# Two column tiles of the first product moved from float32 steps in the delta rule to three-pass products ahead of it

## The chip, the cores and the metric

The kernel runs on one core of one Trainium2 chip. The metric is the device time of one execution in microseconds (us). The median of 3 runs of the kernel before is 1156.22 us (1155.82 to 1157.08).

## What is computed

One inference step of a streaming encoder layer for two groups of requests with the same weights: 512 frames of a new stream and 8 x 16 frames of running streams, 640 tokens of width 1024 in all. The layer begins with one product of the tokens with a wide weight matrix:

```
h = x @ w_in        # columns: DeltaNet q|k|v, decay and beta logits, output gate z,
                    # window attention q|k|v, memory attention q, three gates per channel
branch 1: gated DeltaNet (convolution of width 4 + SiLU on q|k|v, q and k normalised, chunked delta rule)
branch 2: sliding window attention;  branch 3: attention into 256 memory tokens
u = sum_b sigmoid(gate_b) * (branch_b @ w_branch[b]);  x = LN1(alpha*x + u @ w_o);  x = LN2(alpha*x + relu(x @ w_up)^2 @ w_down)
```

In the delta rule, each chunk of 128 tokens and each of 4 heads has a triangular system to solve (`triangular_solve` in the reference); then a scan over the chunks carries the state.

## The kernel before, in words

The 640 tokens lie along the columns, in two halves of 320. The first product without its gates has 26 column tiles of 128 columns each (12 of q, k and v, which are convolved; 4 of z; 4 + 1 + 1 + 4 of the two attentions). Each tile adds up over 8 blocks of the width 1024. They are made in two ways.

**In three passes.** `NPRE` tiles are computed first. Weights and tokens are split into a high part (a cast to float32r) and a low part (the rest), and each block is high x high, high x low, low x high, in two halves of 320 columns (`product3`, line 810): 48 matmuls a tile. Two weight slots alternate, so tiles go in pairs i with s = 0 and 1. For each tile SP loads 512 KB (`first_load`), ScalarE casts the high part (`first_high`, line 2183, after the product that last read the slot), GpSimd subtracts the low part (line 2758), TensorE multiplies, and VectorE (s = 0) or ScalarE (s = 1) copies the result from PSUM (`read_tile`, lines 1508 and 2201). Each engine's order of work is written out by hand. Through the last three pairs TensorE also makes the sums of squares of q and k (`norm`, line 876), of which ScalarE takes logarithm and exponential (`lengths`, line 2241; `inverse_lengths`, line 2248), and VectorE multiplies (`normalised`, line 1587).

**As float32 steps.** The other `NFILL` tiles are computed straight from float32, without parts, inside the delta rule: one step is one of the 8 blocks, a 128x512 matmul (line 927) and a 128x128 one (line 930), each of which leaves two records in the trace. Two further tiles' worth of such steps (16, line 906) belong to the keys and values of the memory tokens. The table `FILL_FIRST` says how many steps TensorE issues ahead of each stage of the delta rule (`fill_before`); `FILL_EACH` gives one to each `sel`.

The delta rule on TensorE, in order: for each of five groups of tokens the transposes `vtr` and `ktr` (line 954), `qk` and `kk` (line 948); then 15 selections `sel` (line 977); four transposes `xtr`; three levels, each of products `y`, products `x` and transposes `xt`; then the scan (`vn`, `ks`, `go`, `ds`, `on`). VectorE multiplies the results of `qk` and `kk` by decays (lines 1625, 1635), reduces the diagonal blocks (line 1641), adds up the selections (lines 1648, 1651), writes `XT` (line 1653) and adds each level (line 1662). ScalarE takes the exponentials of the decays, copies results (line 2314) and picks columns (line 2320). GpSimd masks blocks (line 2763). The PSUM banks 0 to 4 go round, and a stage waits until the result five stages back has been read.

Two things stand between the first product and the delta rule: TensorE waits for the copies of the last two tiles, and VectorE waits with `nbeg` (line 1604) for two exponentials that stand behind the last tile's copy in ScalarE's order (lines 2291, 2292).

Of the kernel before, what the change touches and what calls it, by code (L numbers as in the profile page):

```python
# [62 lines left out]
def pair_index(c, p):  # L63

    return p if c == 0 else NUNIT + PAIRS * (c - 1) + p
# [6 lines left out]
def factor_count(c, name, p):  # L72
    return NPRE + 2 + len(FACTORS) * pair_index(c, p) + FACTORS.index("S23" if name in ("S2", "S3") else name) + 1

# [94 lines left out]

NPRE = 20
NFILL = 26 - NPRE


def fill_plan():

    steps, ends, done = {}, [], 0
    for r, (stage, n) in enumerate(ROUNDS):
        if stage in FILL_FIRST and n in FILL_FIRST[stage]:  # L180
            k = FILL_FIRST[stage][n]
        else:
# [3 lines left out]
        while len(ends) < done // KT:  # L186
# [3 lines left out]


FILL_EACH = {"sel": 1}
FILL_FIRST = {"vtr": {0: 3, 1: 1, 2: 1, 3: 1, 4: 1}, "kk": {4: 2}, "sel": {0: 5}, "xtr": {0: 2},
              "y": {0: 4, 4: 4, 8: 3}, "x": {0: 2, 4: 2}, "xt": {4: 3},
              "vn": {0: 1, 1: 2, 3: 2, 4: 2}, "ks": {0: 1, 2: 2, 3: 2}, "go": {3: 1}, "on": {0: 1, 4: 1}, "ds": {3: 1}}
FILL_STEPS, FILL_END = fill_plan()

# [1 line left out]
def build(nc, xT, memT, w_h, w_ab, w_mem, w_piece, w_mix, w_tiles, conv_w, conv_s, dt_b, a_log, norm_w,  # L199
          sinks, sinks_row, ln1, ln2, s0, ckT, cvT, cv, cmkT, cmv, consts,  # L200
          o_y, o_ps, o_pconv, o_pk, o_pv, o_pm, o_ss, o_sconv, o_skT, o_svT):
    with ExitStack() as ctx:
# [12 lines left out]
        def sem(name):  # L215
            if name not in semaphores:
                semaphores[name] = ctx.enter_context(nc.semaphore(name))
            return semaphores[name]
# [13 lines left out]
        h3 = h_sb.rearrange("p (k t) -> p k t", k=HT)  # L232
# [277 lines left out]
        def halves_of(dst, b0, split):  # L510

            if not split:
                return [(dst[:, 0:HALF], ps[b0][:, 0:HALF]), (dst[:, HALF:TOK], ps[b0 + 1][:, 0:HALF])]
            prompt, streams = padded(dst)
            return [(prompt[:, 0:HALF], ps[b0][:, 0:HALF]), (prompt[:, HALF:NP], ps[b0 + 1][:, 0:NP - HALF]),
                    (streams, ps[b0 + 1][:, NP - HALF:HALF].rearrange("p (b s) -> p b s", b=NB))]
# [34 lines left out]
        def _(sp):  # L551
            def load(dst, src, name):
                sp.dma_start(dst, src).then_inc(sem(name), 16)
# [15 lines left out]
            def first_load(i):  # L569
                for s in range(2):  # L570
                    sp.wait_ge(sem("wa_high"), 2 * i + 1 + s)
                    sp.wait_ge(sem("wa_low"), 2 * i + 1 + s)
                    load(ring[:, s * 1024:(s + 1) * 1024], wtile(w_h, 2 * i + s), f"wa{s}_in")
# [5 lines left out]

            for i in range(2, NPRE // 2):  # L580
                first_load(i)
# [9 lines left out]
            def fill_load(f):  # L591
                if f == 1:
                    sp.wait_ge(sem("h_mm"), NPRE)
                if f >= 4:
                    sp.wait_ge(sem("fill_mm"), f - 3)
                load(fill_w[f % 4], w_h[NPRE + f], f"quarter{f % 4}_in")

            fill_load(0)
            sp.wait_ge(sem("wa_high"), NPRE + 2)
            sp.wait_ge(sem("wa_low"), NPRE + 2)  # L600
# [878 lines left out]
        def _(dve):  # L1479
            steps = [0]  # L1480

            def then_wait(ins):

                steps[0] += 1
                ins.then_inc(sem("dve_step"), 1)
                dve.wait_ge(sem("dve_step"), steps[0])
# [98 lines left out]
            def normalised(n):  # L1585
                dve.wait_ge(sem("norm_exp"), n + 1)
                dve.scalar_tensor_tensor(qkv3[:, n, :], qkv3[:, n, :], P ** -0.5 if n < H else 1.0, rn[n],
                                         ALU.mult, ALU.mult).then_inc(sem("qk_norm"), 1)
# [11 lines left out]
            read_tile(9, h3[:, 6, :], False)  # L1600
            for n in range(4, 8):
                normalised(n)
            dve.wait_ge(sem("ecol_out"), 4)
            then_wait(dve.scalar_tensor_tensor(nbeg, beta, -1.0, nbeg, ALU.mult, ALU.mult))

# [320 lines left out]
            x, t = gate_x, gate_sum_raw  # L1926
# [250 lines left out]
        def _(act):  # L2177
            def first_high(i, s, first=False):

                act.wait_ge(sem(f"wa{s}_in"), 16 * (i + 1))  # L2180
                if not first:
                    act.wait_ge(sem("h_mm"), 2 * i + (s - 1))
                act.copy(wa[s][0], ring[:, s * 1024:(s + 1) * 1024]).then_inc(sem("wa_high"), 1)  # L2183
# [14 lines left out]
            def read_tile(i, dst, split):  # L2198
                act.wait_ge(sem("h_mm"), 2 * i + 2)
                for d, b in halves_of(dst, 2, split):  # L2200
                    last = act.copy(d, b)
                last.then_inc(sem("h_out_a"), 1)
# [33 lines left out]
            def lengths(*ns):  # L2236

                for n in ns:
                    for j, c in enumerate((slice(0, NP), slice(NP, TOK))):
                        act.wait_ge(sem("norm_mm"), 2 * n + j + 1)  # L2240
                        act.activation(rn[n][:, c], norm_bank(2 * n + j)[:, 0:c.stop - c.start], ACT.Ln, bias=eps[:, 0:1]
                                       ).then_inc(sem("norm_out"), 1)

            def inverse_lengths(*ns):

                for n in ns:
                    act.wait_ge(sem("norm_out"), 2 * n + 2)
                    act.activation(rn[n], rn[n], ACT.Exp, scale=-0.5).then_inc(sem("norm_exp"), 1)
# [10 lines left out]
            first_high(9, 1)  # L2259
            lengths(7)  # L2260
            inverse_lengths(*range(8))
            read_tile(9, h3[:, 7, :], False)

            read = [0]

# [644 lines left out]
```

## Time and profile before

| | us |
|---|---|
| median of 3 runs | 1156.22 |
| the profiled execution | 1154.41 |
| its span, first to last instruction | 1152.6 |
| TensorE busy | 1127.7 |
| VectorE busy | 676.2 |
| ScalarE busy | 470.2 |
| GpSimd busy | 168.5 |

The profile is of one execution. Its times begin at the span's start. A matmul's end is modelled and the next one starts before it, so the time that a matmul takes from its engine is the distance between starts, not the length printed. "PE" is TensorE, "DVE" VectorE, "ACT" ScalarE, "POOL" GpSimd. The granted clock is a share of 2.4 GHz, and its other level is 1.2 GHz.

### The profile page before, as it was taken

The page shows a single profiled execution, that of the slowest core. Times are in us where ns is not written, and L with a number is a line of the kernel's source. Part 1 is how long each engine was busy: PE and PEld are TensorE (multiplying, and loading weights), DVE is VectorE, ACT ScalarE, POOL GpSimd, SP SyncE. Part 2 cuts the span into 40 slices and gives each one's busy share as a digit, 9 for nine tenths or more (in the row PEclk, how much of TensorE's full clock was granted, in tenths as well). Part 3 has the DMA queues.
Part 4 walks back from the last instruction along what each step waited for, and adds up shares of the span by engine and source line. Part 5 has one row for each costly group of instructions (what it writes and reads, how often), then busy time and mean ns, then how long its engine had stood idle before and what let it go on. Part 6 is the DMA issues. An engine that isn't in the chain of part 4 may idle for free.

```text
span 1152.6 us, 17875 instructions
## 1 busy us (share of the span) xinstructions
PE 1127.7 (98%) x7145; PEld 1006.2 (87%) x7145; DVE 676.2 (59%) x1048; ACT 470.2 (41%) x887; POOL 168.5 (15%) x115
## 2 busy tenths in 40 slices
PE   9999998999998999999999999999999999999997
PEld 9999986676667888899999988998899899889975
DVE  3765447432276455567887646437695278348647
ACT  4542455314564455644433332232364146315520
POOL 3233214021442112141111002000000000000000
PEclk9999999999999999999999999999999999999999
DMA  7223233007263222240222450123122222322132
GB/s 240 65 74 118 75 102 24 20 1 215 73 204 108 98 85 103 102 147 30 100 92 73 157 160 14 43 79 115 55 74 89 95 75 72 111 73 74 55 129 91
DMA packets 55252, 106.90 MB, mean 93 GB/s; under 512 B 11102, under 2 KB 32134, under 8 KB 54022
## 3 DMA queue, kind: packets, MB, share of 16 engines
q1 hardware_dynamic: 55174, 105.81, 28.5%
q8 instruction: 55, 0.90, 0.3%
q14 instruction: 23, 0.19, 0.1%
HBM read 99.32 MB, written 7.40 MB: 93 GB/s over the span
## 4 chain that ended last, share of the span: by engine, by line
PE 80%; DVE 3%; ACT 1%; issue 1%; DMA 0%; DVEq 0%
PE psum L1305 24%; PE psum L810 15%; PE psum L1424 13%; PE psum L1272 6%; PE psum L1289 4%; PE psum L948 3%; PE psum L927 3%; PE psum L906 2%; PE psum L1154 1%; PE psum L1171 1%; PE psum L930 1%; PE psum L1133 1%; PE psum L1117 1%; PE psum L954 1%; PE psum L1178 1%
## 5 line engine op out<-in xcount | busy, mean ns | idle before, releaser
L1305 PE MATMUL psum<-w_high,hid_low 128*128 128x512 f32 x280 | 108.9, 389 | 0.0
L1305 PE MATMUL psum<-w_high,hid_high 128*128 128x512 f32 x280 | 108.9, 389 | 0.0
L1305 PE MATMUL psum<-w_low,hid_high 128*128 128x512 f32 x280 | 108.9, 389 | 0.0
L1724 DVE TENSOR_TENSOR w_low<-raw,w_high 128x1024 fp32r<-128x1024 f32 (+2 forms) x44 | 56.7, 1289 | 80.3 <-ACT w_high L2415 79.9
L2415 ACT CAST w_high<-raw 128x1024 fp32r<-128x1024 f32 (+2 forms) x44 | 47.1, 1069 | 128.3 <-PE psum L1305 104.9
L810 PE MATMUL psum<-xa_high,wa_high 128*128 128x320 f32 x320 | 74.5, 314 | 0.0
L810 PE MATMUL psum<-xa_low,wa_high 128*128 128x320 f32 x320 | 73.6, 311 | 0.0
L810 PE MATMUL psum<-xa_high,wa_low 128*128 128x320 f32 x320 | 73.5, 311 | 0.0
L1305 PEld LDWEIGHTS psum<-w_high,hid_low 128*128 128x128 f32 x280 | 52.6, 188 | 11.0
L1305 PEld LDWEIGHTS psum<-w_high,hid_high 128*128 128x128 f32 x280 | 52.6, 188 | 10.7
L1305 PEld LDWEIGHTS psum<-w_low,hid_high 128*128 128x128 f32 x280 | 52.6, 188 | 10.7
L2758 POOL TENSOR_TENSOR wa_low<-ring,wa_high 128x1024 fp32r<-128x1024 f32 x18 | 45.0, 2501 | 95.7 <-ACT wa_high L2183 95.7
L2677 ACT CAST w_high<-slots 128x512 fp32r<-128x512 f32 (+1 forms) x36 | 27.2, 764 | 68.0 <-PE psum L1424 37.7
L810 PEld LDWEIGHTS psum<-xa_high,wa_high 128*128 128x128 f32 x320 | 53.6, 190 | 0.7 <-ACT wa_high L2183 0.5
L810 PEld LDWEIGHTS psum<-xa_high,wa_low 128*128 128x128 f32 x320 | 54.1, 190 | 0.0
L810 PEld LDWEIGHTS psum<-xa_low,wa_high 128*128 128x128 f32 x320 | 54.0, 190 | 0.0
L2797 POOL TENSOR_TENSOR piece_low<-ring,piece_high 128x512 fp32r<-128x512 f32 x24 | 33.6, 1399 | 119.8 <-ACT piece_high L2346 119.8
L1531 DVE SCALAR_TENSOR_TENSOR ring<-arena,small,ring 128x664 f32<-128x664 f32 x36 | 44.9, 1248 | 1.3
L1424 PE MATMUL psum<-token_low,w_high 128*128 128x320 f32 x144 | 44.5, 309 | 0.0
L1424 PE MATMUL psum<-token_high,w_low 128*128 128x320 f32 x144 | 44.5, 309 | 0.0
L1424 PE MATMUL psum<-token_high,w_high 128*128 128x320 f32 x144 | 44.5, 309 | 0.0
L810 PE MATMUL psum<-x_high,w_high 128*128 128x320 f32 x176 | 43.0, 311 | 1.4 <-DVE w_low L1724 1.4
(444 smaller groups left out, 3041.7 us busy)
## 6 DMA issues: line engine op xcount, KB each, us to landing
raw<-w_tiles SPq DMA_DIRECT2D x60, 512.0 KB, 3.6
ring<-w_h SPq DMA_DIRECT2D x18, 512.0 KB, 3.6
ring<-w_piece SPq DMA_DIRECT2D x24, 256.0 KB, 2.7
gate_raw<-w_mix SPq DMA_DIRECT2D x12, 512.0 KB, 4.4
pair_raw<-w_tiles SPq DMA_DIRECT2D x12, 512.0 KB, 4.5
work<-cmkT SPq DMA_DIRECT2D x8, 512.0 KB, 4.3
work<-cmv SPq DMA_DIRECT2D x8, 512.0 KB, 5.9
raw<-w_mix SPq DMA_DIRECT2D x13, 256.0 KB, 2.9
```

Of the source, the lines that this page charges most:

```text
L810: mm = pe.matmul(ps[b0 + half][:, 0:HALF], weights[weight][:, c], act[part][:, k, half * HALF:(half + 1) * HALF], start=start and k == 0 a ...
L927: pe.matmul(ps[6 - f % 2][:, :], w, x3[:, k, 0:NP], start=k == 0, stop=k == KT - 1)
L948: mm = pe.matmul(b[:, h, :], lhsT(h), rhs(h), start=True, stop=True)
L1272: mm = pe.matmul(b, gate_factor[name][weight][:, k], tokens[part][:, k], start=k == 0 and i == 0, stop=k == 3 and i == 2)
L1289: mm = pe.matmul(ps[6 - 2 * j + half][:, 0:HALF], branch_parts[j][weight][:, k], op[1 + br][part][:, k, half * HALF:(half + 1) * HALF], st ...
L1305: mm = pe.matmul(column_quads(ps[bank][:, :]), act[part][:, k, tok(t)], column_quads(weights[weight])[:, :, kk * P:(kk + 1) * P], start=st ...
L1424: mm = pe.matmul(b, factor[name][weight][:, k * P:(k + 1) * P], tokens[part][:, k], start=k == 0 and i == 0, stop=k == 3 and i == 2)
L1531: ins = dve.scalar_tensor_tensor(acc, xw, ww, acc, ALU.mult, ALU.add)
L1724: dve.tensor_tensor(w_low[slot][:, 0:width], raw[slot][:, 0:width], w_high[slot][:, 0:width], ALU.subtract).then_inc(sem("low_out"), 1)
L2415: act.copy(w_high[slot][:, 0:width], raw[slot][:, 0:width]).then_inc(sem("high_out"), 1)
L2758: pool.tensor_tensor(wa[s][1], ring[:, s * 1024:(s + 1) * 1024], wa[s][0], ALU.subtract).then_inc(sem("wa_low"), 1)
L2797: pool.tensor_tensor(piece_parts[n % 2][1], piece_raw[n % 2], piece_parts[n % 2][0], ALU.subtract).then_inc(sem("piece_low"), 1)
```

## The change

`NPRE` goes from 20 to 22 and `NFILL` with it from 6 to 4. The two tiles get their casts, subtractions, products and copies in the orders of the five engines; 16 float32 steps go from `FILL_FIRST`: one of `vtr` 4, one of `kk` 4, three of `sel` 0, one of `xtr` 0, one of `y` 0, two each of `x` 0, `y` 4, `x` 4 and `y` 8, and one of `xt` 4. The 16 steps of the memory tokens, in the scan, stay.

```diff
-NPRE = 20
+NPRE = 22
 NFILL = 26 - NPRE
...
 FILL_EACH = {"sel": 1}
-FILL_FIRST = {"vtr": {0: 3, 1: 1, 2: 1, 3: 1, 4: 1}, "kk": {4: 2}, "sel": {0: 5}, "xtr": {0: 2},
-              "y": {0: 4, 4: 4, 8: 3}, "x": {0: 2, 4: 2}, "xt": {4: 3},
+FILL_FIRST = {"vtr": {0: 3, 1: 1, 2: 1, 3: 1}, "kk": {4: 1}, "sel": {0: 2}, "xtr": {0: 1},
+              "y": {0: 3, 4: 2, 8: 1}, "xt": {4: 2},
               "vn": {0: 1, 1: 2, 3: 2, 4: 2}, "ks": {0: 1, 2: 2, 3: 2}, "go": {3: 1}, "on": {0: 1, 4: 1}, "ds": {3: 1}}
...
             for n in range(4, 8):
                 normalised(n)
+            read_tile(10, h3[:, 8, :], False)
             dve.wait_ge(sem("ecol_out"), 4)
...
             lengths(7)
             inverse_lengths(*range(8))
+            first_high(10, 0)
             read_tile(9, h3[:, 7, :], False)
+            first_high(10, 1)
+            read_tile(10, h3[:, 9, :], False)
```

## Rows read from the trace of the kernel before

**Rows 1.** The page: TensorE's busy time, and the chain that ended last.
```profile
PE 1127.7 (98%) x7145; PEld 1006.2 (87%) x7145; DVE 676.2 (59%) x1048; ACT 470.2 (41%) x887; POOL 168.5 (15%) x115
...
PE 80%; DVE 3%; ACT 1%; issue 1%; DMA 0%; DVEq 0%
```

**Rows 2.** TensorE's waits, 165 to 200: line, releaser, total, times, longest.
```profile
PE psum L977 <- ACT arena L2320: 1.1, 1, 1.1
```

**Rows 3.** TensorE in order of time: first and last pair of tile 19 (start, length).
```profile
158.74 0.46 PE L810 MATMUL psum<-xa_high,wa_high 128*128 128x320 f32 x2
...
165.49 0.46 PE L810 MATMUL psum<-xa_high,wa_low 128*128 128x320 f32 x2
```

**Rows 4.** TensorE in order of time: one float32 step, and what follows it.
```profile
169.07 1.02 PE L927 MATMUL psum<-x_sb,fill_w 128*128 128x512 f32 x2
...
170.15 1.04 PE L954 MATMUL psum<-cst,arena 128*128 128x128 f32 x8
```

**Rows 5.** ScalarE's exponentials in order of time; casts and subtractions, ns min/median/max.
```profile
157.46 5.13 ACT L2248 ACTIVATE arena<-arena 128x640 f32<-128x640 f32 x8
...
L2183 ACT CAST wa_high<-ring x18: 1046/1059/1078, 18.9 to 152.1; 128x1024 fp32r<-128x1024 f32 x18
L2758 POOL TENSOR_TENSOR wa_low<-ring,wa_high x18: 2367/2409/2987, 20.0 to 153.2; 128x1024 fp32r<-128x1024 f32 x18
```

**Rows 6.** TensorE in order of time, 186 to 200, to the first selection.
```profile
186.48 1.02 PE L927 MATMUL psum<-x_sb,fill_w 128*128 128x512 f32 x2
...
191.49 1.06 PE L948 MATMUL psum<-arena 128*128 128x128 f32 x8
192.39 1.02 PE L927 MATMUL psum<-x_sb,work 128*128 128x512 f32 x2
...
199.09 0.77 PE L977 MATMUL psum<-arena,cst 128*128 128x300 f32 x2 [1.13 <-ACT arena L2320]
```

**Rows 7.** VectorE and ScalarE in order of time, 189 to 202; idle before in brackets.
```profile
189.53 0.69 DVE L1625 TENSOR_TENSOR work<-psum,arena 128x512 f32<-128x512 f32 x1 [0.99 <-PE psum L948]
...
192.69 0.69 DVE L1635 TENSOR_TENSOR arena<-psum,arena 128x512 f32<-128x512 f32 x1 [1.77 <-PE psum L948]
...
193.69 4.77 DVE L1641 TENSOR_REDUCE arena<-work 128x64 f32<-128x512 f32 x5
...
201.52 0.45 DVE L1648 TENSOR_TENSOR arena<-psum,arena 128x280 f32<-128x280 f32 x1 [0.58 <-PE psum L977]
...
198.49 1.76 ACT L2320 ACTIVATE arena<-arena 128x300 f32<-128x300 f32 x4 [7.13 <-DVE arena L1641]
```

**Rows 8.** In order of time: TensorE's four `xtr` and the step behind; VectorE's `XT`.
```profile
221.18 1.91 PE L954 MATMUL psum<-cst,arena 128*128 128x128 f32 x16
222.93 1.02 PE L927 MATMUL psum<-x_sb,work 128*128 128x512 f32 x2
...
219.64 3.10 DVE L1653 TENSOR_TENSOR arena<-arena,cst 128x512 f32<-128x512 f32 x5
```

**Rows 9.** In order of time: x of level 4, y of level 5; last y copy; masks.
```profile
232.99 3.74 PE L948 MATMUL psum<-arena 128*128 128x128 f32 x32
...
242.64 3.74 PE L948 MATMUL psum<-arena,work 128*128 128x128 f32 x32
...
231.03 0.59 ACT L2314 COPY arena<-psum 128x512 f32<-128x512 f32 x1 [0.31 <-PE psum L948]
...
228.39 4.97 POOL L2763 TENSOR_TENSOR work<-arena,cst 128x512 f32<-128x512 f32 x4 [28.54 <-PE psum L948]
```

**Rows 10.** Stages (PE, PEld, DVE, ACT, POOL busy, granted clock, DMA share, GB/s); TensorE around 351.
```profile
86.00:89.00 3.00, 3.00 (x13) 3.00 (x12) 0.09 (x1) 1.47 (x2) 1.90 (x1) 0.50 0.02 8
...
352.00:355.00 3.00, 3.00 (x13) 3.00 (x12) 2.66 (x8) 1.18 (x6) 1.28 (x1) 0.50 0.47 165
...
351.41 0.53 PE L810 MATMUL psum<-o_high,piece_high 128*128 128x320 f32 x2 [3.11 <-DVE o_low L1708]
...
356.56 0.60 PE L1154 MATMUL psum<-cst,work 128*128 128x128 f32 x4
```

## The prediction

> **What bounds the kernel now.** I read the page first: TensorE is busy for 98% of the span, and the chain that ended last runs through it for 80% [rows 1]. So what counts is TensorE's own time plus its waits, wherever it waits. I then read its waits around the delta rule; the largest that this change touches is 1.13 us ahead of the line 977 product of `sel` 0, for ScalarE [rows 2]. Then the order of time around each place where a float32 step is added or taken away: starts, not the printed lengths, because matmuls overlap. Last, what the other engines had finished when TensorE came to the same place.
>
> **Two tiles more in the first stage.** A tile in three passes is 24 pairs of 128x320 products. Their starts run from 158.74 to 165.49, 23 intervals of 0.2935 us [rows 3], so a tile takes 24 x 0.2935 = 7.04 us and two take 14.1 us. TensorE has no idle time between tiles here, so the whole of it lies on the path. `norm` is asked for n below 8 only, so nothing else is added between the new tiles.
>
> Their weights could be late. Tile 19, the last one now, ends at 158.74 + 7.04 = 165.78. In the new ScalarE order the cast for tile 20 stands behind the eight exponentials of line 2248, which end at 157.46 + 5.13 = 162.59; then the cast takes 1.06 and GpSimd's subtraction 2.41 in the middle, 2.99 at most [rows 5]. That is 166.06 with no time to hand over, so TensorE waits 0.3 us, up to 0.9 with the longest subtraction. I take **0.5 us**, near the middle row with two handovers; a gain is excluded, since nothing was idle there. Tile 21's cast stands behind the read of tile 19, and its weights have the 7 us of tile 20: I cost it at nothing, with 3.5 us of cast and subtraction under that cover. The added loads stand in SP's queue behind the casts of two tiles earlier, over 7 us ahead: nothing. The added read on VectorE is behind the last four normalisations and ahead of `nbeg`, which already waits for ScalarE's work behind the read of the last tile; that moves with the tile, so the delta rule starts in the same relation to TensorE as before. The brow rows that SP loads wait for the last tile's subtraction and so keep their lead too.
>
> **Sixteen float32 steps fewer.** A step is one 128x512 and one 128x128 product; two starts lie 169.07 to 170.15, 1.08 us [rows 4]. Sixteen are 17.3 us of TensorE's time, and as work alone the move saves 17.3 - 14.1 = 3.2 us. But a step is worth its 1.08 only where nothing else ends later. Place by place:
>
> - Transposes of tile 4 and kk 4, one step each. VectorE waited 0.99 us for the qk product and 1.77 us for the kk product there [rows 7], so it follows TensorE, whose steps lie between 186.48 and 191.49 [rows 6]. Gain 2.1 of 2.2, since the first wait is 0.1 short of a step; at the far end, with VectorE's work between the two products in the way, 1.6.
> - Selection 0, three steps of five. Behind kk 4 come VectorE's product (192.69), five reductions (193.69, 4.77 us without a pause), ScalarE's pick (198.49), and only then TensorE at 199.09 [rows 6, 7]. This chain is 6.7 us from the end of kk 4 and holds no TensorE work. The five steps cover 5.4 us of it. Two cover 2.2, so the wait grows from 1.13 to 1.13 + 3.24 = 4.4 us: gain **nothing**.
> - Transposes ahead of the levels, one step of two. TensorE would come at 221.18 - 1.08 = 220.10; VectorE writes the five tiles of `XT` from 219.64, 0.62 us each [rows 8], so the fourth is there at 222.1, its transpose takes 1.75 / 4 = 0.44, and the group ends at 222.6 in place of 222.93 (1.75 is 222.93 - 221.18). Gain 0.3.
> - The levels, ten steps (y 0: one; x 0, y 4, x 4, y 8: two each; xt 4: one). At x 0 TensorE would come at 232.99 - 2.16 = 230.83. ScalarE's last copy of y runs from 231.03 to 231.62, and only the fourth x product needs it, three quarters of the group's 3.74 us later [rows 9]. GpSimd makes the masks of the next level from 228.39 in 4.97 us; the y products that need them start 14.3 us behind 228.39 now, at 242.64, and 14.3 - 4.3 = 10 us behind it then [rows 9]. Level 5 repeats the pattern, with one more step gone and the mask still some 5 us ahead. Nothing ends later than TensorE: gain 10 x 1.08 = 10.8. If this cover failed at one level, a wait of up to 2 us would stand there.
>
> Sixteen steps in the scan after it stay. Sum so far: 14.1 + 0.5 - 2.1 - 0 - 0.3 - 10.8 = **+1.4 us**.
>
> **The clock after the longer wait.** TensorE now idles 3.11 us ahead of line 810 at 351.41. Twelve pairs that take 12 x 0.2935 = 3.52 at full clock then last from 351.41 to 356.56, 5.15 us: 1.63 us are lost, and the granted clock from 352 to 355 is 0.50, the 1.2 GHz level [rows 10]. From 86 to 89 the same 0.50 follows small matrices of the decays, there without idle time [rows 10]. The new wait of 4.4 us is longer than 3.11, and behind it TensorE is what limits: VectorE waits for the selection products, 0.58 us at the second [rows 7]. So a half clock is paid in full. Bounds: nothing if the clock stays, 3.3 us if two such stretches come. I take the row it is nearest to, **+1.6 us**. The Trainium skill, "TensorE: Matmul & The Clock Gate", section "HAM oscillation", says that gaps in the matmuls put TensorE back to half clock and each next burst starts slow; it speaks against this change, and rows 10 agree. The same page, Part 1, says that the number of slow matmuls differs from run to run of one kernel, which no run here shows; by it the price would not be a fixed 1.6, and the sum would lie between 1.4 and the upper bound.
>
> Sum: 1.4 + 1.6 = **+3.0 us**. The profiled execution took 1154.41 us (its span 1152.6 and 1.8 around it), 1.8 below the median of the runs, 1156.22. I set the difference on the median: 1159.2 us.
>
> **Rivals.**
> B, the clock holds: the wait of 4.4 us comes but TensorE goes on at 2.4 GHz. For it: one row of idle time is thin evidence, and dense steps stand right ahead of the wait. Against: the 3.11 us. It gives +1.4, 1157.6, between 0.5 and 2.2 with the stall's bounds.
> C, not slower: the reductions come earlier, so that the three steps ahead of selection 0 count after all. The place is VectorE between kk 4 and `sel` 0; it decides if that chain shrinks from 6.7 to under 3.5 us. It gives 1.4 - 3.2 = -1.8, 1154.4, and -2.3 if the stall at tile 20 is absent. For it: the steps are over half of what TensorE does there, and as pure work the change saves 3.2. Against: the five reductions have no pause between them, and all stand behind kk 4 in VectorE's order.
> D, worse: two slow stretches, or one and a stall at tile 20 with a longer subtraction: 1.4 + 0.5 + 3.3 = +5.2, 1161.4.
>
> **How the numbers follow.** Forecast 0.53, B 0.20, C 0.12, D 0.15. A measurement of this kernel can tell 0.2% from no change, 2.3 us. The forecast's own spread is +2.0 to +4.0 (lower where part of the slow stretch falls into the wait, higher with the bounds of the stall and of the first two steps), so 0.07 of it is within 0.2%; B is within but for 0.01; C is half within and half faster; D is slower. Slower 0.62, within 0.2% 0.32, faster 0.06. The range holds the forecast, B from +0.4 and D up to its sum, and leaves out C and the tail of D: 1156.6 to 1161.4. The likeliest case alone spans 1158.2 to 1160.2.
>
> **What would show it.** Right: 48 pairs more in the first stage and a wait under 1 us ahead of tile 20; a wait near 4.4 us at line 977; 0.50 granted in the first steps behind it; the levels without idle time, 10.8 us shorter; the scan after them unchanged. Wrong: a wait at line 977 under 2 us (then C), no half clock there (B), waits ahead of the x or y products, or a changed wait for the memory tokens ahead of line 906.

## The result and the profile after

The changed kernel took 1164.81 us (median of 4 runs, 1162.50 to 1165.84), the kernel before 1156.65 in the same runs (1155.82 to 1157.37): ratio 1.0075, 95% interval 1.0062 to 1.0088. It is **slower by 0.75%**. The forecast was slower, 1159.2, with a range up to 1161.4; the time lies above the range. Of all runs below, one (of the five-step version with the loop, in the section on the memory weights) took 1865.97 us at a mean granted clock of 0.556, and its ratio leaves that run out.

The profiled execution took 1162.50 us, its span 1160.7 against 1152.6. The page of the changed kernel, in the two rows that answer to [rows 1]:

```profile
PE 1126.7 (97%) x7177; PEld 1010.5 (87%) x7177; DVE 678.0 (58%) x1050; ACT 471.6 (41%) x887; POOL 175.8 (15%) x117
...
PE 78%; DVE 3%; ACT 1%; issue 1%; DMA 0%; DVEq 0%
```

TensorE is busy 1.0 us less in a span that is 8.1 us longer. So the change did take work from TensorE; what it added is waiting, and work at the lower clock, which counts as busy time (as work alone the move saves 3.2). TensorE's waits from 160 to 280 in the changed kernel (line, releaser, total, times, longest):

```profile
PE psum L930 <- ACT arena L2286: 5.5, 1, 5.5
PE psum L906 <- issue: 2.3, 1, 2.3
PE psum L948 <- DVE arena L1624: 1.9, 2, 1.2
PE psum L810 <- issue: 1.4, 1, 1.4
```

The wait of 1.1 at line 977 [rows 2] is gone. In its place stands 5.5 at line 930, which is no selection but the 128-column half of a float32 step. Two more are new in size: 2.3 ahead of line 906, the first product with the memory tokens, and 1.4 ahead of line 810, tile 20. The same kernel in order of time, with the anchors of the ledger below (start, length, idle before in brackets):

```profile
165.66 0.46 PE L810 MATMUL psum<-xa_high,wa_low 128*128 128x320 f32 x2
167.50 0.53 PE L810 MATMUL psum<-xa_high,wa_high 128*128 128x320 f32 x2 [1.39 <-issue]
...
181.36 0.46 PE L810 MATMUL psum<-xa_high,wa_low 128*128 128x320 f32 x2
...
205.20 1.06 PE L948 MATMUL psum<-arena 128*128 128x128 f32 x8
206.09 1.02 PE L927 MATMUL psum<-x_sb,fill_w 128*128 128x512 f32 x2
206.95 0.39 PE L930 MATMUL psum<-x_sb,fill_w 128*128 128x128 f32 x2
207.17 1.02 PE L927 MATMUL psum<-x_sb,work 128*128 128x512 f32 x2
213.72 0.79 PE L930 MATMUL psum<-x_sb,work 128*128 128x128 f32 x2 [5.53 <-ACT arena L2286]
214.31 1.21 PE L977 MATMUL psum<-arena,cst 128*128 128x300 f32 x2
...
239.44 1.02 PE L927 MATMUL psum<-x_sb,work 128*128 128x512 f32 x2
...
246.26 3.74 PE L948 MATMUL psum<-arena 128*128 128x128 f32 x32
...
253.74 3.74 PE L948 MATMUL psum<-arena,work 128*128 128x128 f32 x32
...
276.73 1.96 PE L906 MATMUL psum<-mem_w,work 128*128 128x512 f32 x4 [2.33 <-issue]
...
358.60 0.87 PE L810 MATMUL psum<-o_high,piece_high 128*128 128x320 f32 x2 [3.08 <-DVE o_low L1709]
```

The kernel before, for the one anchor that its rows do not hold, the first memory product in TensorE's order of time:

```profile
269.50 1.96 PE L906 MATMUL psum<-mem_w,work 128*128 128x512 f32 x4 [0.79 <-DMA work<-memT]
```

A ledger from start to start, the times before from [rows 3, 6, 8, 9, 10] and the row above:

| stretch | before | after | difference | forecast |
|---|---|---|---|---|
| to the last pair of tile 19 | 165.49 | 165.66 | +0.17 | 0 |
| to the last pair of the last tile | 0 | 15.70 | +15.70 | +14.6 (14.1 and a stall of 0.5) |
| to kk 4 | 26.00 | 23.84 | -2.16 | -2.1 |
| kk 4 to selection 0 | 7.60 | 9.11 | +1.51 | 0 |
| selection 0 to the step behind `xtr` | 23.84 | 25.13 | +1.29 | +1.6 clock, -0.3 `xtr` |
| to x of level 4 | 10.06 | 6.82 | -3.24 | -3.24 |
| to y of level 5 | 9.65 | 7.48 | -2.17 | -2.16 |
| to the first memory product | 26.86 | 22.99 | -3.87 | -5.4 |
| to the `o_high` products | 81.91 | 81.87 | -0.04 | 0 |
| to the end of the span | 801.20 | 802.11 | +0.91 | 0 |
| sum | 1152.61 | 1160.71 | +8.10 | +3.0 |

Removed steps came out at 1.08 us each wherever nothing else ended later (3.24 is three of them, 2.17 two, and -3.87 is five less a wait that grew by 1.54). The +0.17 of the first row is luck: TensorE came to the product behind the small matrices at 86.81 in place of 85.11 (85.41 to 87.16 in the other profiles), 1.70 later, and then took 1.53 less to tile 19's last pair, since the 3.4 us at the 1.2 GHz level that the kernel before has there [rows 10] did not come. The change edits neither place. The surplus of 5.1 us over the forecast lies in four places: the stall at tile 20 (+1.1), selection 0 with the clock behind it (+1.4), the memory products (+1.5), the scan's `o_high` products (+0.9).

**The stall.** VectorE, ScalarE and GpSimd of the changed kernel in order of time, around tile 20's weights:

```profile
162.15 3.02 DVE L1587 SCALAR_TENSOR_TENSOR arena<-arena 128x640 f32<-128x640 f32 x4
...
162.67 1.03 ACT L2184 CAST wa_high<-ring 128x1024 fp32r<-128x1024 f32 x1
...
163.78 3.62 POOL L2762 TENSOR_TENSOR wa_low<-ring,wa_high 128x1024 fp32r<-128x1024 f32 x1 [8.02 <-ACT wa_high L2184]
```

The cast ran when the prediction had it, 162.67 against 162.59. The subtraction took 3.62 us, more than the longest of 18 before, 2.987 [rows 5]. It ran beside VectorE's second four normalisations, which end at 165.17, 1.39 us after its start; against the 2.37 us of an undisturbed one (the shortest of the 18) it is 1.25 late.

**Selection 0.** VectorE and ScalarE of the changed kernel in order of time:

```profile
207.40 4.71 DVE L1642 TENSOR_REDUCE arena<-work 128x64 f32<-128x512 f32 x5
...
212.15 1.37 ACT L2324 ACTIVATE arena<-arena 128x300 f32<-128x300 f32 x3 [6.99 <-DVE arena L1642]
213.43 0.24 ACT L2286 COPY arena<-psum 128x128 f32<-128x128 f32 x1
```

Before selection 0 stand seven steps of the transposes and of kk, and two of its own: nine. A float32 tile has eight. The ninth is the first of the next tile; its 512-column product goes to another bank and starts at 207.17, but its 128-column product overwrites the one bank (`ps[7]`) that both tiles use and waits for ScalarE's copy of the first tile. That copy stands in ScalarE's order behind three picks, which wait for VectorE's reductions. So TensorE came to selection 0 a copy and a half step behind the picks. In the kernel before the ninth step stood ahead of kk 4, before the reductions and the picks.

**The clock.** Stretches of the changed kernel (columns as in [rows 10]):

```profile
210.00:214.00 4.00, 0.28 (x1) 0.28 (x2) 2.40 (x4) 1.85 (x5) 3.52 (x3) 0.60 0.00 0
214.00:217.00 3.00, 3.00 (x6) 1.66 (x7) 0.94 (x2) 1.02 (x3) 0.00 (x0) 0.50 0.00 0
...
360.00:364.00 4.00, 4.00 (x17) 4.00 (x16) 1.92 (x6) 1.19 (x5) 0.62 (x1) 0.50 0.19 74
```

The 1.2 GHz level was granted while TensorE still idled, and the first selections ran at it. Read in single microseconds, that stretch is 6.8 us long, about half of it in the wait. The one at the `o_high` products is 6.8 us too, 3.4 before; there the idle time ahead is the same, 3.08 and 3.11 [rows 10].

### The profile page after: what moved, and what is told of

Same layout as the page of the kernel before. It is cut to its first block, busy times and chain, and to the rows that moved or that the text cites. A ratio compares the mean times of both kernels' runs of the same rounds, so it can differ in the third digit from the quotient of the medians.

```text
span 1160.7 us, 17952 instructions
## 1 busy us (share of the span) xinstructions
PE 1126.7 (97%) x7177; PEld 1010.5 (87%) x7177; DVE 678.0 (58%) x1050; ACT 471.6 (41%) x887; POOL 175.8 (15%) x117
## 4 chain that ended last, share of the span: by engine, by line
PE 78%; DVE 3%; ACT 1%; issue 1%; DMA 0%; DVEq 0%
PE psum L1305 24%; PE psum L810 15%; PE psum L1424 13%; PE psum L1272 6%; PE psum L1289 4%; PE psum L948 3%; PE psum L906 2%; PE psum L927 2%; PE psum L1154 1%; PE psum L1171 1%; PE psum L1133 1%; PE psum L1117 1%; PE psum L954 1%; PE psum L1178 1%; PE psum L930 1%
## 5 line engine op out<-in xcount | busy, mean ns | idle before, releaser
L810 PE MATMUL psum<-xa_high,wa_high 128*128 128x320 f32 x352 | 81.5, 313 | 3.2 <-DVE xa_low L1500 1.8
L810 PE MATMUL psum<-xa_high,wa_low 128*128 128x320 f32 x352 | 80.2, 309 | 0.0
L810 PE MATMUL psum<-xa_low,wa_high 128*128 128x320 f32 x352 | 80.2, 309 | 0.0
L2762 POOL TENSOR_TENSOR wa_low<-ring,wa_high 128x1024 fp32r<-128x1024 f32 x20 | 51.1, 2556 | 102.8 <-ACT wa_high L2184 102.8
L810 PEld LDWEIGHTS psum<-xa_high,wa_high 128*128 128x128 f32 x352 | 58.3, 188 | 4.6 <-ACT xa_high L2196 2.3
L810 PEld LDWEIGHTS psum<-xa_low,wa_high 128*128 128x128 f32 x352 | 58.9, 188 | 0.0
L810 PEld LDWEIGHTS psum<-xa_high,wa_low 128*128 128x128 f32 x352 | 58.8, 188 | 0.0
```

The lines of the kernel that those rows point to most:

```text
L810: mm = pe.matmul(ps[b0 + half][:, 0:HALF], weights[weight][:, c], act[part][:, k, half * HALF:(half + 1) * HALF], start=start and k == 0 a ...
L2762: pool.tensor_tensor(wa[s][1], ring[:, s * 1024:(s + 1) * 1024], wa[s][0], ALU.subtract).then_inc(sem("wa_low"), 1)
```

## Experiments

All ratios are to the kernel before, run on the same chip beside each. Executions of one kernel spread by 2 to 8 us, and their mean granted clocks with them, so a median can't tell differences of a microsecond. The ledger can, but of one execution: it shows where that execution's time went, and what it shows of the clock can differ in the next.

### ScalarE copies the float32 tile ahead of the picks

```diff
-            read_fills("kk", TT - 1)
+            read_fills("sel", 0)
             act.wait_ge(sem("compact_out"), TT)
```

> ScalarE copies the first float32 tile out of PSUM before its three picks, and not behind them. Theory (the ninth step, ahead of selection 0, is the second tile's first one and waits for that copy): the step goes through at once, TensorE then waits about 4.4 us for the pick alone, selection 0 starts 1.5 us earlier against kk 4 (7.6 us behind its start in place of 9.1), and the time falls by 1.5 us against the changed kernel. Rival (the chain of reductions sets the time, the copy is hidden under it): selection 0 stays 9.1 us behind kk 4, no change.

1163.85 us (5 runs), ratio 1.0070 (1.0045 to 1.0094). TensorE in order of time, then the stretch behind:

```profile
214.64 1.37 PE L977 MATMUL psum<-arena,cst 128*128 128x300 f32 x2 [4.34 <-ACT arena L2324]
```
```profile
214.60:220.00 5.40, 5.36 (x10) 3.22 (x11) 1.72 (x4) 2.14 (x5) 0.83 (x1) 0.50 0.00 0
```

The place of the wait was right: it is now 4.34 us, at the selection's own product, for a pick, as the prediction had it (4.4). kk 4 to selection 0 went from 9.11 to 7.56. But the time is not lower: the selections took 22.69 instead of 21.23, since TensorE now meets the half clock sooner and spends more of it working. Cured alone, the late copy is worth 0.1 us here, against the 1.5 expected. Part of that is the moment at which the lower level began: 6.80 us behind kk 4's start, 5.57 in the changed kernel. The profiled run took 1166.00 us at a mean granted clock of 0.989, another of the five 1158.76 at 0.995, so what the copy is worth in the mean is not shown.

### Tile 20's first cast between the two sets of lengths

```diff
-            inverse_lengths(*range(8))
+            inverse_lengths(*range(4))
             first_high(10, 0)
+            inverse_lengths(*range(4, 8))
```

> The cast of tile 20's weights stands behind four of the eight exponentials in place of all eight. Theory (tile 20 starts late because its weights are cast late and then subtracted in 3.62 us): the wait ahead of tile 20 (1.39 us idle, 1.55 between starts) goes, minus 1.5 us. Rival (tile 20 waits for something else, VectorE's copy of tile 18 or the load): the wait stays.

1161.73 us (4 runs), ratio 1.0063 (1.0041 to 1.0085). VectorE and GpSimd in order of time:

```profile
163.57 4.44 DVE L1587 SCALAR_TENSOR_TENSOR arena<-arena 128x640 f32<-128x640 f32 x4
...
162.68 2.44 POOL L2763 TENSOR_TENSOR wa_low<-ring,wa_high 128x1024 fp32r<-128x1024 f32 x1 [5.51 <-ACT wa_high L2184]
```

The stall is gone: no wait is left between tiles 19 and 21. The same two operations still meet, but now GpSimd begins first and keeps its 2.44, and VectorE's four take 4.44 instead of 3.02. The Trainium skill, "SBUF — State Buffer", section "SBUF: two separate sides", says that the two engines share one pair of ports and that whichever starts first holds it for its whole instruction; both orders here agree, with 1.25 us lost by GpSimd in the one (of the 1.39 in which the normalisations still ran) and 1.42 by VectorE in the other. The wait ahead of the float32 step at selection 0 stays at 5.51.

### Five steps at selection 0, three fewer at the levels

Both edits above, and the three steps that selection 0 had lost come back from `y`:

```diff
-FILL_FIRST = {..., "sel": {0: 2}, ..., "y": {0: 3, 4: 2, 8: 1}, "xt": {4: 2},
+FILL_FIRST = {..., "sel": {0: 5}, ..., "y": {0: 3}, "xt": {4: 2},
```

> Both edits of the other two runs, and five steps ahead of selection 0 again, the three taken from y 4 and y 8. Theory (steps ahead of selection 0 cost nothing, those in the levels cost 1.08 us each, and the clock falls only because of the long wait): no half clock behind selection 0, the wait there near 1.1 us, 13 steps less in the levels: 14.1 - 2.2 - 0.2 - 14.0 = 2.3 us below the kernel before, some 10 below the changed one. Rival (the levels have no more room, waits appear ahead of y 4 or y 8; or the memory tokens' weights come late whatever the plan): 0 to 2 us above the kernel before.

1156.64 us (10 runs), ratio 1.0004 (0.9988 to 1.0021). In order of time:

```profile
211.22 0.77 PE L977 MATMUL psum<-arena,cst 128*128 128x300 f32 x2 [1.14 <-ACT arena L2325]
```

The 2.3 us below the kernel before that were expected did not come. The wait at selection 0 is 1.14, as before [rows 2], the selections take 19.71 (19.70 before) at full clock, and the first memory product stands at 268.79, 0.71 us ahead of the kernel before. But the wait ahead of it is 2.25, and a stretch at half clock follows, as the rival's clause on late memory weights had it. The steps of selection 0 were worth their place not as work but as cover.

### TensorE kept busy through the wait

The first experiment's edit, and four useless 128x512 products into a free bank ahead of selection 0; they are not part of the computation.

```diff
+                if j == 0:
+                    pe.wait_ge(sem("fill_out"), 1)
+                    for _ in range(4):
+                        pe.matmul(ps[6][:, :], fill_w[1][:, 0:P], x3[:, 0, 0:NP], start=True, stop=True)
```

> As the first run, with four 128x512 float32 products of no use (3.4 us) put into the wait ahead of selection 0; their result is not read. Theory (the wait itself costs nothing, but the half clock behind it does): the granted clock stays 1.00 behind selection 0 and the time is 1.6 to 3 us below the first run. Rival (the clock's price is small, or the fall comes anyway): the same time as the first run or more.

1160.21 us (5 runs), ratio 1.0053 (1.0036 to 1.0070). In order of time, and in stretches:

```profile
208.24 3.68 PE L979 MATMUL psum<-x_sb,work 128*128 128x512 f32 x8
212.76 0.77 PE L981 MATMUL psum<-arena,cst 128*128 128x300 f32 x2 [0.84 <-ACT arena L2328]
```
```profile
213.00:217.00 4.00, 4.00 (x16) 2.53 (x16) 2.12 (x5) 2.11 (x6) 0.53 (x1) 1.00 0.00 0
```

Selection 0 comes no earlier than in the first experiment (7.57 behind kk 4), the granted clock is 1.00, and the selections take 19.71. So the half clock behind the wait costs 3.0 us (22.69 - 19.71) where TensorE comes to it without the step's wait.

### One step less at selection 0

```diff
-FILL_FIRST = {..., "sel": {0: 2}, ..., "y": {0: 3, 4: 2, 8: 1}, "xt": {4: 2},
+FILL_FIRST = {..., "sel": {0: 1}, ..., "y": {0: 3, 4: 2, 8: 2}, "xt": {4: 2},
```

> The changed kernel with one float32 step ahead of selection 0 instead of two, and two instead of one at level y8. Theory T (the loss at selection 0 is the step that belongs to the next float32 tile and waits for ScalarE's copy of the one before, which stands behind the picks): without it selection 0 waits for the picks alone, the last key product to selection 0 takes 7.56 us as in the first experiment, instead of 9.11; the ninth step then falls into the gap of selection 1, where the copy is long done and nothing waits for it. Levels 1.08 us more. Rival P (the picks themselves are late, or anything else ahead of selection 0): it stays at 9.11 less at most the one step's 1.08, so 8.0 or more, with the wait at selection 0's own product grown by as much as the step's wait was. Time: 0.5 us under the changed kernel by T, 1.0 over it by P, too near to tell by the median; the trace decides.

1164.00 us (4 runs), ratio 1.0078 (1.0060 to 1.0096). In order of time:

```profile
212.80 1.37 PE L977 MATMUL psum<-arena,cst 128*128 128x300 f32 x2 [5.39 <-ACT arena L2324]
```

kk 4 to selection 0 is 7.53, by the theory's 7.56 and against the rival's 8.0: the ninth step was what held selection 0. The wait is 5.39, now at line 977 for the pick. The selections take 22.60, so again the half clock took the gain back, and the step moved to y 8 cost its 1.08.

### The busy products without the earlier copy

```diff
+            for _ in range(4):
+                pe.matmul(ps[5][:, :], fill_w[0][:, 0:P], x3[:, 0, 0:NP], start=True, stop=True)
             for j in range(BLK - 1):
                 fill_before("sel", j)
```

> The changed kernel with four useless 128x512 products behind the last key product and ahead of the two steps of selection 0, and ScalarE's order left as the change has it. It tells apart what the two losses at selection 0 are worth one without the other. Theory A (both are real: the ninth step waits for the copy behind the picks whatever the clock does, and the half clock follows the long idle time): TensorE's wait at the ninth step shrinks from 5.53 to about 2.0 us (four products of 0.86 fill it), selection 0 still starts 9.1 us behind the last key product, the clock holds, and the selections run in 19.7: kk 4 to selection 14 takes 28.8, against 30.3 in the changed kernel and 27.3 in the kernel before; time 1.5 under the changed kernel. Theory B (only the clock costs; the step's wait hides under it): 27.3. Theory C (a wait of 2 us is enough for the half clock): 30.3 as in the changed kernel.

1163.29 us (4 runs), ratio 1.0066 (1.0041 to 1.0091). In order of time, and in stretches:

```profile
213.96 0.49 PE L930 MATMUL psum<-x_sb,work 128*128 128x128 f32 x2 [2.11 <-ACT arena L2288]
```
```profile
214.00:217.00 3.00, 3.00 (x7) 1.68 (x8) 0.94 (x2) 1.26 (x3) 0.00 (x0) 0.58 0.00 0
```

Theory A got the wait right (2.11 for "about 2.0") and the clock wrong: the half clock came all the same, now 3.4 us long and wholly under work. Theory C holds here. The place, from six kernels (us, kk 4 to selection 0, then to selection 14):

| | kk 4 to sel 0 | sel 0 to 14 | both |
|---|---|---|---|
| before | 7.60 | 19.70 | 27.30 |
| changed | 9.11 | 21.23 | 30.34 |
| earlier copy | 7.56 | 22.69 | 30.25 |
| one step less | 7.53 | 22.60 | 30.13 |
| busy products | 8.87 | 21.29 | 30.16 |
| earlier copy and busy products | 7.57 | 19.71 | 27.28 |

In these executions either cure alone gives 0.1 to 0.2 us back, both together 3.06. Over all thirteen profiles of this document, the 1.2 GHz level came in all six with a wait of 2.11 us or more ahead of selection 0 and in none of the seven with 1.14 or less.

### The late memory weights

The changed kernel's first two loads of memory weights took 6.7 us from issue to landing in the median, before 5.2. SP's loads here stand in the same order in both. What differs is a transfer of another queue. The DMA view of the 7 us ahead of the first memory product, changed kernel:

```profile
q8 instruction: 1, 0.02, 0.9%
q14 instruction: 1, 0.01, 0.3%
...
mem_w<-w_mem SPq DMA_DIRECT2D x2, 256.0 KB, 6.7
```

and the kernel before, where no transfer of instructions lies in the 7 us:

```profile
mem_w<-w_mem SPq DMA_DIRECT2D x2, 256.0 KB, 5.2
```

Queue 8 carries 16 KB packets, 55 in a span, that move when TensorE's stream alone is edited; I take them for its instructions. The trace also holds when each of a load's sixteen parts landed. In the kernel before, the parts of the first load came within 0.37 us, the last of them 0.09 us ahead of the product. In the changed kernel fifteen came 2.05 to 1.62 us ahead of it, and one alone 0.09 ahead: one part was late, and the product followed it. The change adds 32 products and 32 loads (7145 to 7177 on the page), which moves where in the work each packet falls. Three experiments move it on purpose: the third experiment and the changed kernel with TensorE's tiles 2 to 4 written as a loop, so that its stream is 384 instructions shorter, and the kernel before with waits on a semaphore that has long been reached (32 more instructions counted).

```diff
-            for i in range(2, 5):
+            with pe.Fori(2, 5) as i:
                 h_tiles(i)
```
```diff
+                            if i == 9:
+                                for _ in range(4):
+                                    pe.wait_ge(sem("cst_in"), 16)
```

> The five-step version of the third experiment, and TensorE's first-product tiles 2 to 4 written as a loop instead of three copies: the same matmuls in the same order, 384 fewer instructions in TensorE's stream, so that its 16 KB instruction transfers fall elsewhere. Theory F (the late memory weights come from an instruction transfer that falls into their landing on one of the 16 DMA engines): the wait ahead of the memory products goes from 2.25 us back to about 0.8, first landing 5.1 to 5.3 us after its issue instead of 6.6; no stretch at the half clock behind it; the span some 1.5 us (the wait) to 3.2 us (with the 1.7 of the half clock) under the third experiment's 1154.48. The median: 0.3% under the kernel before at the most, 1153 to 1155. Rival S (the landing is late because of what two more early tiles change in the order of the loads): wait still 2.2 to 2.4, time as the third experiment, 1156 to 1157.

> The changed kernel, and only TensorE's tiles 2 to 4 written as a loop. Theory F: the wait ahead of the memory products falls from 2.33 to about 0.8; all else stays: stall ahead of tile 20 of 1.4, selection 0 1.5 late, half clock behind it; the span 1.5 us under the changed kernel's 1160.7, ratio to the kernel before 1.006 in place of 1.0075. Rival S: the wait stays at 2.3 and the ratio at 1.0075.

> The kernel before, with 64 waits on an already satisfied semaphore added to TensorE's stream in tiles 18 and 19, so that its instruction transfers fall 64 instructions earlier in its work, as in the changed kernel; no step, load or order is changed. Theory F: an instruction transfer falls into the landing of the memory weights and the wait ahead of the memory products goes from 0.79 to about 2.3 us, with nothing else changed but the issue of the added waits (64 of them, under 2 us in all by the gaps between the matmuls). Rival S: the wait stays at 0.8. If the page counts the same number of instructions as before, the waits were folded into the matmuls and the run tells nothing.

The changed kernel with the loop: 1161.03 us (4 runs), ratio 1.0053 (1.0038 to 1.0068), against 1.0075 without it and 1.006 expected. Its landing and its wait, from the DMA view and the order of time:

```profile
mem_w<-w_mem SPq DMA_DIRECT2D x2, 256.0 KB, 5.4
```
```profile
275.10 1.95 PE L906 MATMUL psum<-mem_w,work 128*128 128x512 f32 x4 [0.88 <-DMA work<-memT]
```

The kernel before with the added waits: 1158.24 us (10 runs), ratio 1.0026 (1.0016 to 1.0036); no computation, load or order changed, yet:

```profile
q8 instruction: 1, 0.02, 0.9%
...
mem_w<-w_mem SPq DMA_DIRECT2D x2, 256.0 KB, 6.7
```
```profile
270.00 2.57 PE L909 MATMUL psum<-mem_w,work 128*128 128x512 f32 x4 [2.37 <-issue]
```

Of this kernel's 3.6 us in the span, the wait took 1.58; among the rest are a half clock behind it and a longer one at the `o_high` products.

Both directions came out as the fetch theory had them; the rival, by which two more early tiles change the order of the loads, falls. In all nine profiles with queue 8's packet in the landing one part came alone, 1.24 to 1.57 us behind the other fifteen. All nine also have the 8 KB packet of queue 14 in the 7 us, and no run takes that one alone away. In the kernel before with the added waits it started 0.6 us after the fifteen parts had landed, so there it did not begin the delay; what it adds is not separated. The Trainium skill, "Runtime: NRT & Kernel Launch", section "Instruction fetch mechanics", says that an engine fetches its next block of instructions over a DMA queue of its own and that the cost is mostly hidden; here the wait was some 1.5 us longer where such a packet fell into the landing.

The five-step version with the loop: **1153.31 us** (10 runs), ratio 0.9980 (0.9969 to 0.9991), 0.2% faster than the kernel before. In order of time:

```profile
267.40 1.96 PE L906 MATMUL psum<-mem_w,work 128*128 128x512 f32 x4 [0.99 <-DMA work<-memT]
```

In its profile (span 1148.7) the first memory product stands at 267.40, 2.1 us ahead of the kernel before; another 1.8 come from the `o_high` products, where this execution had no half clock after the same 3.08 us of idle time, and that is the execution's luck: the changed kernel with the loop has 3.4 us of it there.

The control, the kernel before with the loop alone (the "fifth experiment" of its text is the five-step version with the loop):

> The kernel before, with only TensorE's tiles 2 to 4 written as a loop: the control for the fifth experiment. If that kernel's gain over before is the trade of tiles for steps (16 steps at 1.08 us off the path against 14.1 us of tiles), this one stands at the kernel before, ratio 1.000 plus or minus 0.001, its ledger the same in every segment. If the gain is the smaller instruction stream itself, this one gains it too, ratio 0.998.

1157.75 us (12 runs), ratio 1.0015 (1.0003 to 1.0026). The loop gains nothing by itself. The expectation that every segment would stay missed three: queue 8's packet now falls into the landing (6.5 us), and the wait ahead of the memory products is 2.16; the product behind the small matrices starts at 86.89 in place of 85.11; and from the `o_high` products to the end it takes 802.7 in place of 801.2, with 6.8 us at the half clock. So this run does not show what the loop alone would do with the packet elsewhere.

### Everything taken away at once

The changed kernel's own step counts with the earlier copy, the busy products, the earlier cast and the loop.

> The changed kernel's own step counts (selection 0 with two steps), with all causes named so far taken away at once: ScalarE's read of the first selection step ahead of the picks, the four busy matmuls that fill the wait ahead of selection 0, the early halves of tile 10's weights ahead of the second four lengths, and the loop for TensorE's tiles 2 to 4. If the ledger is complete (two tiles +14.1, step at kk -2.2, xtr -0.2, ten level steps -10.85, all else as before) the profiled span is 0.8 us above the kernel before, plus or minus one stretch of half clock that comes or not (1.7): 1153 to 1155.5, ratio 1.000 to 1.002. If something else in the change costs time, the ledger shows a segment that differs from before by more than 0.3 us beyond those.

1156.41 us (10 runs), ratio 1.0007 (0.9996 to 1.0018). kk 4 to selection 14 is 27.29 and tile 20 has no stall. The span, 1157.1, is 1.6 us over the expected band, and three places differ: the product behind the small matrices starts at 86.49 in place of 85.11, the wait ahead of the memory products is 1.75 instead of 0.8, and the half clock at the `o_high` products is 6.8 us long. No packet of queue 8 lies in the landing, only the 8 KB one of queue 14; the loads took 6.1, and one part of the sixteen landed 0.9 us behind the others. Whether that smaller packet costs the 0.9 us was not tried.

## Why the prediction was wrong

The direction was right and the size was not: +3.0 forecast, +8.1 in the profile.

- **Two tiles, 14.1:** right; the stretch is 15.70, of which the stall is 1.55 by its row (167.50, due 165.66 + 0.29). **The stall, 0.5 with a bound of 0.9:** mis-sized. The step that failed is the length of the subtraction, taken from the middle of 18 rows, none of which has a normalisation of VectorE beside it: in the kernel before, the last subtraction ends at 155.6 and the first normalisation starts at 158.23. Tile 20's took 3.62 us in place of 2.41. I had noted what stands behind those normalisations and not what runs beside them.
- **Two steps ahead of kk 4, -2.1; `xtr`, -0.3; ten level steps, -10.8:** right, at -2.16, -0.24 (1.29 less the selections' 1.53) and -10.82.
- **Selection 0, gain nothing, wait 4.4:** the chain through VectorE and the pick was right, as the first experiment shows (7.56, 4.34). What failed is that I counted the steps and did not ask which tile each belongs to: the ninth crosses a tile's end and waits for a copy. That put selection 0 another 1.51 late.
- **The clock, +1.6 with a bound of 3.3:** the mechanism was right, the size a row from another place. The stretch was 6.8 us, not 3.4. Together the two terms cost 3.04 here, and 3.0 by the clock alone once the copy comes in time: the upper bound, not the nearest row. The Trainium skill, "TensorE: Matmul & The Clock Gate", Part 1, has the number of slow matmuls differ from run to run, which no run showed when I predicted. The runs now agree with it: ten executions of the third experiment's kernel have mean granted clocks from 0.992 (1158.40 us) to 0.999 (1150.44). The stretch at 86 [rows 10] came in seven of the thirteen profiles, though all make the same products up to there.
- **"The scan after them unchanged":** wrong. The memory wait grew by 1.54, through TensorE's own stream of instructions, which no part of the prediction looked at. It named a changed wait ahead of line 906 as a sign of error, without a price. The `o_high` products cost 0.91 more. The two added tiles are not shown to cause that: the stretch there is 6.8 us also in the kernel before with the added waits or the loop, and 3.4 in the changed kernel with the loop. It was 6.8 in nine of the ten profiles with a wait of 1.75 us or more ahead of the memory products, and 3.4 or absent in the three with 0.99 or less; whether it follows from that wait or from chance was not tried.

Rival B (the clock holds) and rival C (the three steps count after all) fell: the reductions still take 4.7 us behind kk 4. Rival D, two slow stretches or a longer stall, was nearest, at +5.2; it lacked the memory wait (1.54), the longer stretch at the `o_high` products (0.91) and half a microsecond of the stall.

## What to carry to other kernels

Work put into a gap is worth more than its own time: while it covers the gap, the engine does not idle into a lower clock, so what fills the longest gap is the last work to take away; take it from the places where nothing waits. Of a step that moves, ask which buffer it writes and whose read it then waits for, not only how long it lasts. And when a change leaves a wait far behind it longer by a microsecond or two, look for instruction transfers beside the load before blaming the schedule; the same kernel with a few instructions more or less tells. And of a single trace ask what of its time is the clock of that execution.

## What had not been expected of the hardware

- A 16 KB transfer of queue 8 beside a 256 KB load: in the nine profiles that have it (and an 8 KB one of queue 14 with it), landing after 6.5 to 6.7 us, one part of sixteen late, and a wait of 2.16 to 2.37; in three that have no instruction packet there, 5.2 to 5.5 and 0.79 to 0.99; the one with queue 14's alone lies between, 6.1 and 1.75. Added waits that had long been reached (32 more instructions counted) made the kernel before 0.26% slower.
- Idle time of 2.11 us ahead of selection 0 was followed by the 1.2 GHz level, and idle time of 0.84 there was not. Ahead of the memory products, 2.25 to 2.37 was followed by it in some kernels (the first and third experiment, the added waits) and not in others (the changed kernel).
